# HGRN part of a decoder step: where the samples' outer products and the second scan stand in line

## The edit

Two lines move. On PE, in every HGRN step, the fill for the second half of r goes from behind the samples' outer products (and, in the first step of a unit, behind the sample projection) to ahead of them. On DVE, in every HGRN step, the scan of head 1 goes ahead of the copy of the values' second half, so that both scans stand in a row.

```diff
@@ -610,8 +610,8 @@
             pe_update(e, p, h)
         pe_fm(e, st, "q", 1)
         pe_fm(e, st, "r", 0)
+        pe_fm(e, st, "r", 1)
         pe_mid(e, s)
-        pe_fm(e, st, "r", 1)
         pe_late(e, s)
         for h in range(p.nh):
             pe_output(e, p, h)
@@ -1207,8 +1207,8 @@
                 if p.nh == 2:
                     dve_masked(e, p, 1)
                 dve_scan(e, st, 0)
+                dve_scan(e, st, 1)
                 dve_v(e, st, 1)
-                dve_scan(e, st, 1)
                 dve_early(e, s)
                 for h in range(2):
                     if h < p.nh:
```

## The program it belongs to

```
h = x @ w_in                                  # one combined projection, D_MODEL = 1024
GLA : q, k, v, gate r; log_alpha = log_sigmoid(low-rank(x)) / 16    # 4 heads, 128 x 256
HGRN: q = silu(hq); f = lb + (1 - lb) * sigmoid(hf)                 # 8 heads, 128 x 128
      log_f = log f; k = (1 - lb) * sigmoid(-hf); v = hi
S_t = diag(exp(g_t)) S_{t-1} + k_t v_t^T ;  o_t = S_t^T q_t         # both, chunkwise
o = rmsnorm_per_head(o) * silu(r)             # then a projection per mixer
merged = sigmoid(mg_a) * p_a + sigmoid(mg_b) * p_b
out = layernorm(alpha * x + merged @ w_out)
```

## Baseline

| what | value |
|---|---|
| median of 3 runs | 901.71 us (901.07 to 911.81) |
| the profiled execution | 902.99 us; span of its slowest core, core 0, 901.2 us |
| spans of the 8 cores | 893.6 to 901.2 us |
| busy, core 0 | PE 821.7 us (91%), DVE 506.3 (56%), ACT 462.8 (51%), POOL 359.5 (40%) |
| mean granted TensorE clock, core 0 | 0.982 |
| the HGRN steps | about 259 to 575 us of the span |

### Its profile

How to read it: one execution, slowest core, us unless ns; L and a number is a source line. 1 busy time by engine, 2 the same in 40 slices (tenths; PEclk the granted TensorE clock), 3 DMA queues, 4 the chain that set the end, 5 groups by cost and what they waited for, 6 DMA issues and landing times.

```text
span 901.2 us, 17880 instructions; the slowest of 8 cores (893.6 to 901.2 us)
## 1 busy us (share of the span) xinstructions
PE 821.7 (91%) x5706; PEld 476.3 (53%) x5762; DVE 506.3 (56%) x941; ACT 462.8 (51%) x752; POOL 359.5 (40%) x365
## 2 busy tenths in 40 slices
PE   7899999999999989898898989799699999999871
PEld 2456656566665556554555555455355555554330
DVE  1346666666676676778777667822122222225896
ACT  2366666674765666776666577523011111115654
POOL 4034344444444455455545544622112222113654
PEclk9999999999999999999999999999899999999997
DMA  8962825536543325434342552214508220116422
GB/s 125 165 114 98 158 85 130 107 100 136 109 115 89 89 74 134 94 90 107 89 83 71 136 105 85 59 54 137 98 1 140 48 48 16 32 47 226 198 93 97
DMA packets 52330, 89.66 MB, mean 99 GB/s; under 512 B 29344, under 2 KB 34912, under 8 KB 51088
## 3 DMA queue, kind: packets, MB, share of 16 engines
q1 hardware_dynamic: 42704, 59.16, 22.5%
q0 software_dynamic: 9536, 29.36, 19.9%
HBM read 85.18 MB, written 26.28 MB: 124 GB/s over the span
## 4 chain that ended last, share of the span: by engine, by line
PE 71%; DVE 11%; issue 8%; ACT 5%; DMA 3%; DVEq 0%; POOLq 0%; POOL 0%; ACTq 0%; SPq 0%
PE R L874 24%; PE R L656 23%; PE R L668 11%; DVE yt L1435 4%; DVE P L1273 2%; PE O L713 2%; PE O L890 2%; PE X L698 1%; ACT yt L996 1%; PE O L718 1%; DMA wu<-fw 1%; PE X L890 1%; DMA kd<-keT 1%; DMA xT<-xb 1%; PE R L682 1%
## 5 line engine op out<-in xcount | busy, mean ns | idle before, releaser
L656 PE MATMUL R<-xT,wu 128*128 128x512 bf16 x1248 | 290.5, 381 | 10.6 <-DVE S L1354 5.0
L656 PEld LDWEIGHTS R<-xT,wu 128*128 128x128 bf16 x1280 | 121.0, 98 | 143.1 <-issue 16.0
L469 POOL TENSOR_TENSOR G<-G,rst 128x512 f32<-128x512 f32 x64 | 93.7, 1482 | 96.9 <-ACT rst L1063 96.9
L874 PE MATMUL R<-xT,wu 128*128 128x413 bf16 (+1 forms) x640 | 121.1, 342 | 9.6 <-DMA wu<-fw 7.1
L668 PE MATMUL R<-wu,xT 128*128 128x256 bf16 x1024 | 123.5, 275 | 1.4
L874 PE MATMUL R<-onT,wu 128*128 128x413 bf16 (+1 forms) x640 | 118.8, 338 | 0.5 <-DVE so L1363 0.5
L446 POOL TENSOR_TENSOR mT<-m,thb 128x413 bf16<-128x413 f32 (+1 forms) x40 | 42.2, 1055 | 180.1 <-DVE thb L1412 180.1
L668 PEld LDWEIGHTS R<-wu,xT 128*128 128x128 bf16 x1024 | 98.2, 98 | 19.7 <-issue 5.2
L1408 DVE SCALAR_TENSOR_TENSOR m<-tha,R 128x413 f32<-128x413 bf16 (+1 forms) x40 | 23.4, 586 | 150.8 <-PE R L874 150.8
L1136 ACT ACTIVATE tha<-R 128x413 bf16<-128x413 f32 (+1 forms) x40 | 20.7, 517 | 152.4 <-PE R L874 152.4
L493 POOL TENSOR_TENSOR Sbf<-P,EbL 128x512 bf16<-128x512 f32 x64 | 65.9, 1038 | 76.9 <-DVE P L1273 76.9
(11 more groups left out here) (149 smaller groups left out, 1147.7 us busy)
## 6 DMA issues: line engine op xcount, KB each, us to landing
S<-s SPq DMA_DIRECT2D x32, 512.0 KB, 3.8
s<-S SPq DMA_DIRECT2D x32, 512.0 KB, 3.3
wu<-wh POOLq DMA_DIRECT2D x16, 512.0 KB, 7.5
wu<-fw POOLq DMA_DIRECT2D x8, 1024.0 KB, 10.3
xt<-xtok SPq DMA_DIRECT2D x16, 512.0 KB, 9.2
y<-yt SPq DMA_DIRECT2D x16, 512.0 KB, 2.6
wu<-wg POOLq DMA_DIRECT2D x12, 512.0 KB, 11.1
xT<-xb POOLq DMA_DIRECT2D x3, 1024.0 KB, 29.9
```

The costliest lines, as they stand in the source:

```text
L469: e.tensor_tensor(G[p.w2][:, j, :], G[p.w2][:, j, :], rst[:, 0 if p.gla else j, :], op=ALU.mult).then_inc(t1_pool.s, t1_pool.up(p.s, j))
L656: mm = e.matmul(bank, lhsT=wu[st.slot][:, col:col + 128], rhs=xT[:, c, st.t0:st.t0 + BLK], start=(c == 0), stop=(c == 7))
L874: mm = e.matmul(bank[:, 0:n], lhsT=w[:, w0 + c * 128:w0 + (c + 1) * 128], rhs=rhs, start=(c == 0), stop=(c == 7))
```

## Measured

Change in run time: -3.0%.

The changed kernel takes 878.46 us (median of four runs, 876.63 to 878.78) against 902.07; the ratio is 0.9697 with a 95% interval of 0.963 to 0.9765. The profiled execution took 878.63 us, its slowest core (core 2) spans 876.8 us.

The account below looks back on a forecast made before the run. PE, 71% of the chain of waits, was taken to bound the kernel. -25.2 - 3.5 + 6.8 + 1.3 - 3.3 = -23.9 from the profiled 902.99 us gave 879; forecast 874 to 884, range 870 to 891.

Parts of the forecast that it names:

- Second outer product: In 15 HGRN steps PE's wait for the SiLU of q goes, each worth 0.45 us more than listed: -25.2 us.
- Scan ahead of the copy: DVE's second scan takes 1.23 us instead of 2.33, so DVE runs 1.09 us earlier from there on.
- blocking and sharing: POOL and DVE wait out each other's whole instructions (taken), or share rate, which makes the sum some 4 us worse.
- The sign that POOL's multiply would lengthen: In the profile after, POOL's first multiply should lengthen while the second scan reads 1.23 us.
- f1: In three steps the f fill's wait for S goes and a value-fill wait of 0.5 us replaces it: -3.5 us.
- The sample keys: PE's key transposes newly wait about 1.7 us for DVE in steps 17, 21, 25 and 29: +6.8 us.
- kd: PE waits for step 25's transposed keys, issued by SP behind the state store: +1.3 us.
- The clock: Two of three half-clock stretches in the HGRN steps go, one stays: -3.3 us, bounds 0 to -5.
- Rival B: Small matmuls standing together drop TensorE to 1.2 GHz; 24 drops in the HGRN steps give 917 us; chance 0.03.
- Rival A: POOL's multiply comes first, the scan stays at 2.33 us, DVE gains nothing: 891 us; chance of 884 to 892: 0.22.
- Rival D: Little or nothing: SiLU's wait moves ahead of the outputs, for POOL's Sbf or normalisation; chance of 892 to 903 us: 0.08.

Follow-up runs that it names:

- e3: The kernel before with PE's move, DVE in its old order, and POOL's multiply of G held until the second scan is done: 879.0 us, ratio 0.9729.
- e5: The full change run again, unaltered, on the chip of e6 to e8: 878.28 us, ratio 0.9726.
- e6: e4 with SP issuing the two transposes of keT ahead of the store of S in second steps: 869.31 us, ratio 0.9625.
- e10: e6 run once more, unaltered, beside e9: 869.04 us, ratio 0.9621.
- e4: The full change with DVE writing the sample keys ahead of keT in second steps: 877.84 us, ratio 0.9722.
- e7: The full change with PE's key transposes in second steps moved behind the previous step's outputs: 884.56 us, ratio 0.9795.
- e8: e7 with the transposes of keT issued ahead of the store of S in second steps: 885.82 us, ratio 0.9798.
- e2: The kernel before with DVE's move alone, the second scan ahead of the value copy, PE in its old order: 880.73 us, ratio 0.9758.
- e9: e6 with PE's move undone: 878.62 us, ratio 0.9732.
- e1: The kernel before with PE's move alone, r's second fill ahead of the outer products, DVE in its old order: 892.86 us, ratio 0.9881.

## Review

### Why the prediction was right, and where not

It forecast 879 us and a ratio clear of noise; 878.46 came. The mechanism of the two moves is right; that the sum came out to within a microsecond is in part luck, as errors of some 2 us in it cancelled. By its steps:

- *Second outer product.* All 15 waits are gone, as said. That each had cost about 0.45 more than its listed wait was not tested by itself.
- *Scan ahead of the copy.* Both scans take 2.34 together, and POOL's two multiplies 2.95 where they took 3.42. e3 shows that the long scan is made by POOL's multiply and by nothing else in DVE's order. Of the two readings, blocking and sharing, the full change shows the first: the scan keeps its time though POOL starts before it ends (e3 above). The sign that POOL's multiply would lengthen holds against the 2.50 of e3, not against the 3.42 of before, when the scan held it up longer.
- *f1.* Right in kind. The wait that takes its place is 0.2, not 0.5, in each of three steps.
- *The sample keys.* 6.0 us against 6.8: 1.6 in three steps, as worked out, and 1.2 in step 17, which I had priced like the others.
- *kd.* One wait of 0.6 behind step 25, where 1.3 was said; in e5 it is 1.4.
- *The clock* was the mis-sized term on the slowest core. I let two of three half-clock stretches go. The windows of the core with the longest span show two in second steps, just behind the wait for the keys, and a third in the merge:

```profile
437.90:441.30 3.40, 3.40 (x10) 1.16 (x9) 0.75 (x3) 0.84 (x3) 3.40 (x4) 0.50 0.92 194
513.00:516.40 3.40, 3.40 (x10) 1.21 (x9) 0.54 (x2) 1.05 (x2) 2.92 (x3) 0.50 0.99 195
557.40:560.80 3.40, 3.40 (x12) 1.50 (x10) 3.30 (x11) 0.00 (x0) 2.17 (x4) 0.50 0.22 88
```

So of the 3.3 us one stretch, 1.6, came in the HGRN steps of this core. It depends on the core: before, the eight cores have 25 stretches in the HGRN steps (none to five on a core), after, 10 (none to two). On a mean core that is 1.9 fewer, close to the two that were let go. On the slowest core the sum held because f1, keys and kd were each 0.7 to 0.8 us dearer in it than on the chip, 2.3 in all, which made up for the clock. With the clock and those three terms corrected the HGRN part of the sum is about -24.5; 22.7 was measured between the two slowest cores. With 1.9 stretches at 1.64 for the clock it is about -26; 24.6 was measured in the mean of the eight. Either way 1.4 to 1.8 us stay open; the listed waits undercount a little, the keys' by about 0.2 each.

Rival B, that small matmuls standing together drop the clock, is not borne out: in the full change, on all eight cores, every stretch of the HGRN steps begins in a second step and none in a first one, where outer products, sample projection and outputs now follow each other. e6 and e10, which keep PE's order and remove its waits for the keys and kd, have none on any core. Counted over the HGRN steps of the eight cores there are also 14 in e3, 2 in e4, 26 in e7 and in e8, and none in e2 and e9. So the stretches go with PE's idle time between small matmuls, at the keys above all; the f fills' waits for S of up to 1.7 us in e2 and e9 brought none. What in such a wait decides was not separated.

Rival A put the time without DVE's gain at 891; e1 shows that case with 892.86, a change of 1.2% instead of 2.7% (e5). That the number is so near is luck: the keys, the value fills and kd wait less than A has them, and SiLU, scores, outputs and the clock, which A has at nothing or as before, make up for it. Rival D's place, Sbf ahead of the outputs, shows among the listed waits in e1 only.

### What to carry to other kernels

When two edits attack one wait from both sides, price each alone and then look for the wait that comes next: here the second edit was worth 2 to 3 us until the sample keys and the transposes were out of the way, and 9.6 after. The scan that took 2.33 us beside POOL's multiply instead of 1.23 was a question of who started; ordering the scan ahead, or letting POOL wait, gave the same time here (878.46 and 879.0 us). Moving work away from a wait can release the engine that lengthens it (e7).

### What was not expected of the hardware

DVE instructions with one SBUF input were blocked by POOL as well: a cast of 32 columns took 1.24 us instead of 0.17 and two of 16 columns with a column constant 1.50 instead of 0.48 (e7). The Trainium skill, SBUF — State Buffer, Who interferes with whom, names copy, cast and tensor_scalar among the operations that can take the ports shared with POOL, under conditions on their operands; the trace agrees. And a DMA transpose that usually lands after 2.5 us landed late when it was issued behind a 512 KB store: after 7.1 us before, up to 9.6 in the full change and up to 8.9 in e4. Issued ahead of the store it landed after 2.5 again in step 25, and after 4.2 at most in the HGRN steps (e6). What the weight load that follows adds was not separated.
